# Gathered rows given to TensorE or VectorE by a table of step lengths

**Profile.** How to read it: one execution, slowest core, us unless ns; L and a number is a source line. 1 busy time by engine, 2 the same in 40 slices (tenths; PEclk the granted TensorE clock), 3 DMA queues, 4 the chain that set the end, 5 groups by cost and what they waited for, 6 DMA issues and landing times.

```text
span 1922.5 us, 15799 instructions
## 1 busy us (share of the span) xinstructions
PE 1392.4 (72%) x4730; PEld 772.1 (40%) x4730; DVE 1398.3 (73%) x2989; ACT 506.6 (26%) x1371; POOL 578.9 (30%) x516
## 2 busy tenths in 40 slices
PE   8978865666676889678767589868778676554565
PEld 7766543433433444433334254443344333311121
DVE  2544279799987866594687886487478898898876
ACT  2211123222222222241251222242134122222221
POOL 0000033344442423242243332133234244343551
PEclk9999887878887899889988789979989878878776
DMA  5340298999999999999999999999999999999995
GB/s 195 117 174 2 99 400 344 374 360 406 354 382 418 374 424 423 405 369 421 423 397 423 354 423 425 424 372 382 424 422 400 422 366 391 412 385 405 394 422 211
DMA packets 86948, 688.13 MB, mean 358 GB/s; under 512 B 9664, under 2 KB 9920, under 8 KB 12624
## 3 DMA queue, kind: packets, MB, share of 16 engines
q0 software_dynamic: 73728, 536.90, 68.9%
q1 hardware_dynamic: 13136, 150.21, 18.9%
HBM read 686.03 MB, written 1.05 MB: 357 GB/s over the span
## 4 chain that ended last, share of the span: by engine, by line
DMA 34%; DVE 30%; PE 21%; issue 10%; ACT 3%; POOL 2%; SPq 0%; DVEq 0%; ACTq 0%; POOLq 0%
DMA ring<-peer_uv,idx 32%; PE banks L679 12%; DVE ring L1538 8%; DVE acc L1549 8%; PE banks L953 4%; PE banks L806 3%; DVE cand L1172 2%; POOL ring L656 2%; DVE arena L1172 2%; DMA wbuf<-shared_w_kv 1%; PE banks L817 1%; DVE expert L1422 1%; DVE topi L1350 1%; DVE scores L1353 1%; DVE topi L1359 1%
## 5 line engine op out<-in xcount | busy, mean ns | idle before, releaser
L656 POOL DMA_INDIRECT ring<-peer_uv,idx x512 | 578.7, 1130 | 1310.6 <-DVE acc L1549 901.8
L953 PE MATMUL banks<-ring,diag 128*128 128x512 f32 x1024 | 617.9, 742 | 311.1 <-ACT diag L1139 298.9
L1538 DVE CUSTOM_DVE_ANT_0 ring<-ring,x_rows 128x1024 f32<-128x1024 f32 x512 | 615.4, 1222 | 296.2 <-DMA ring<-peer_uv,idx 291.7
L953 PEld LDWEIGHTS banks<-ring,diag 128*128 128x128 f32 x1024 | 218.3, 231 | 631.6 <-ACT diag L1139 415.8
L1549 DVE SCALAR_TENSOR_TENSOR acc<-ring,wts,acc 128x1024 f32<-128x1024 f32 x252 | 323.3, 1283 | 0.2
L679 PE MATMUL banks<-wbuf,xT 128*128 128x512 f32 x640 | 288.8, 605 | 11.5 <-DMA wbuf<-attn_w_q 5.7
L1132 ACT ACTIVATE gel<-dots 128x2 f32<-128x2 f32 x256 | 51.9, 203 | 829.8 <-DVE dots L1538 829.3
L679 PE MATMUL banks<-xT,wbuf 128*128 128x128 f32 (+1 forms) x1344 | 197.3, 308 | 3.1 <-DMA wbuf<-peer_w_query 1.6
L679 PEld LDWEIGHTS banks<-xT,wbuf 128*128 128x128 f32 x1344 | 184.6, 194 | 22.6 <-issue 10.6
L679 PEld LDWEIGHTS banks<-wbuf,xT 128*128 128x128 f32 x640 | 123.0, 195 | 163.9 <-issue 147.6
L980 ACT ACTIVATE arena<-banks 128x512 f32<-128x512 f32 (+2 forms) x128 | 75.2, 598 | 254.0 <-PE banks L679 159.5
(11 more groups left out here) (144 smaller groups left out, 915.1 us busy)
## 6 DMA issues: line engine op xcount, KB each, us to landing
wbuf<-shared_w_kv SPq DMA_DIRECT2D x24, 2048.0 KB, 12.0
wbuf<-peer_w_query SPq DMA_DIRECT2D x15, 2048.0 KB, 14.0
wbuf<-attn_w_q SPq DMA_DIRECT2D x12, 2048.0 KB, 11.9
wbuf<-dn_w_in SPq DMA_DIRECT2D x8, 2048.0 KB, 8.4
ring<-peer_uv,idx POOLq DMA_INDIRECT x512, 10.1
wbuf<-attn_w_out SPq DMA_DIRECT2D x4, 2048.0 KB, 11.7
ring<-dn_w_out SPq DMA_DIRECT2D x2, 2048.0 KB, 15.6
sub_keys_t<-peer_sub_keys SPq DMA_DIRECT2D x16, 256.0 KB, 8.2
```

Source lines behind the costliest of these rows:

```text
L656: eng.indirect_dma_start(row(q), None, uv_tab[g // 2], bass.IndirectOffsetOnAxis(ap=idx[:, at:at + 1], axis=0))\
L953: ins = eng.matmul(banks[:, c * SLICE:(c + 1) * SLICE], lhsT=diag[:, (turn % DIAGS) * P:(turn % DIAGS + 1) * P], rhs=row(q)[:, D + c * SLI ...
L1538: eng.tensor_tensor_reduce(up, up, xtile(g % 2), 1.0, 0.0, ALU.mult, ALU.add, dots[:, k:k + 1]).then_inc(dotted, 1)
```

**Old kernel.**

| what | value |
|---|---|
| time, median of 3 | 1924.59 us |
| the profiled execution's own time | 1924.26 us |
| its span | 1922.5 us |
| VectorE busy | 1398.3 us (73%) |
| TensorE busy, matmuls | 1392.4 us (72%) |
| bytes moved by DMA | 688.13 MB, mean 358 GB/s |
| of these by the gathers | 536.90 MB |
| highest of the 40 slices | 425 GB/s |

**Reference program.**

```python
def block(xb):                                   # 128 tokens
    qh = (xb @ w_query).reshape(t_blk, PEER_HEADS, 2, PEER_QDIM // 2)
    sc = jnp.einsum('thcd,hckd->thck', qh, sub_keys)
    top_s, top_i = lax.top_k(sc, PEER_TOPK)
    ...
    best_s, pos = lax.top_k(cand_s, PEER_TOPK)
    idx = jnp.take_along_axis(cand_i, pos, axis=-1)
    gate = jax.nn.softmax(best_s, axis=-1)
    u = jnp.take(u_tab, idx, axis=0)
    act = jax.nn.gelu(jnp.einsum('thkd,td->thk', u, xb), approximate=False)
    vsel = jnp.take(v_tab, idx, axis=0)
    return jnp.einsum('thk,thkd->td', gate * act, vsel)
```

**Change tried.** The owner of each row is now worked out when the program is built. `row_owners` walks the places in order and keeps three sums: what the DMA has brought, what TensorE and what VectorE has done, the last two raised to the first at each pair and increased by the table's lengths of the steps placed there. Each row of the pair goes to the engine whose sum would be lower with it. A pair can thus have both rows on one engine; waits, weights and diagonals are counted by owner, and there are 3 diagonals in place of 2.

```diff
-DIAGS = 2
+DIAGS = 3
...
-def rows_done(row):
-
-    return row // 2 + 1
+COST = {
+    "scores": (9.0, 0.0), "query": (8.0, 0.0), "sc": (1.0, 0.0),
+    "top": (0.0, 6.8), "best": (0.0, 5.1), "gates": (0.0, 1.6), "experts": (0.0, 4.5), "shares": (0.0, 0.7),
...
+    "masked": (2.0, 0.0), "after_masked": (0.0, 1.5), "doubled": (2.0, 0.0), "after_doubled": (0.0, 1.5),
...
+    "begun": (14.0, 0.0), "finished": (7.0, 0.0), "normed": (3.8, 10.0), "mixed": (2.2, 0.0),
+    "x2": (2.2, 0.0), "slice": (7.2, 0.0), "rotated": (0.0, 0.9), "turned": (0.7, 0.0),
...
+}
+PAIR_LOAD = 4.9
+SLICE_LOAD = 4.9
+DOTS_COST = 2.3
+ADD_COST = (2.0, 1.25)
+
+def row_owners():
+
+    loaded = tensor = vector = 0.0
+    owners = []
+    for g in range(4):
+        for steps in gather_steps(g):
+            loaded += PAIR_LOAD + SLICE_LOAD * sum(len(step_weights(*st)) for st in steps)
+            tensor = max(tensor, loaded) + sum(COST[st[0]][0] for st in steps)
+            vector = max(vector, loaded) + sum(COST[st[0]][1] for st in steps) + DOTS_COST
+            for _ in range(2):
+                if tensor + ADD_COST[0] <= vector + ADD_COST[1]:
+                    tensor += ADD_COST[0]
+                    owners.append("tensor")
+                else:
+                    vector += ADD_COST[1]
+                    owners.append("vector")
+    return owners
...
+def pair_rows(turn, owner):
+
+    return [row for row in (2 * turn, 2 * turn + 1) if owner_of(row) == owner]
...
                 if q >= RING:
-                    eng.wait_ge(tensor_rows if q % 2 else vector_rows, rows_done(q - RING))
+                    owner = owner_of(q - RING)
+                    eng.wait_ge(tensor_rows if owner == "tensor" else vector_rows, rows_upto(q - RING, owner))
...
+            def add_rows(g, i):            # TensorE
+
+                for q in pair_rows(BATCHES * g + i, "tensor"):
+                    n = rows_upto(q, "tensor")
+                    first = n == (group_rows(g - 1, "tensor") if g else 0) + 1
+                    if first and g:
+                        eng.wait_ge(sums_taken, g)
+                    eng.wait_ge(diag_ready, n)
+                    eng.wait_ge(landed[q % RING], 16 * (q // RING + 1))
+                    at = (n - 1) % DIAGS * P
+                    for c in range(2):
+                        ins = eng.matmul(banks[:, c * SLICE:(c + 1) * SLICE], lhsT=diag[:, at:at + P],
+                                         rhs=row(q)[:, D + c * SLICE:D + (c + 1) * SLICE],
+                                         start=first, stop=n == group_rows(g, "tensor"))
+                    ins.then_inc(tensor_rows, 1)
...
+                for owner in ("vector", "tensor"):            # ScalarE, after the gelu
+                    for q in pair_rows(turn, owner):
+                        e = q % 2
+                        ins = eng.activation(wts[:, k + e:k + e + 1], gel[:, k + e:k + e + 1], ACT.Copy,
+                                             scale=mine[:, e:e + 1])
+                        if owner == "vector":
+                            ins.then_inc(wts_ready, 1)
+                            continue
+                        did(ins)
+                        did.wait()
+                        n = rows_upto(q, "tensor")
+                        if n > DIAGS:
+                            eng.wait_ge(tensor_rows, n - DIAGS)
+                        at = (n - 1) % DIAGS * P
+                        eng.activation(diag[:, at:at + P], ident, ACT.Copy,
+                                       scale=wts[:, k + e:k + e + 1]).then_inc(diag_ready, 1)
...
+            def add_rows(g, i):            # VectorE
+
+                for q in pair_rows(BATCHES * g + i, "vector"):
+                    ...
+                    eng.wait_ge(wts_ready, n)
+                    if n > (group_rows(g - 1, "vector") if g else 0) + 1:
+                        eng.wait_ge(vector_rows, n - 1)
+                        ins = eng.scalar_tensor_tensor(acc[:, :], down, w, acc[:, :], ALU.mult, ALU.add)
+                    else:
+                        ins = eng.tensor_scalar(acc[:, :], down, w, None, ALU.mult)
+                    ins.then_inc(vector_rows, 1)
```

More of the change, by code:

```diff
@@ L312, in free @@
             eng.wait_ge(self.taken_sem[b], before)
-def rows_done(row):
-    return row // 2 + 1
+COST = {
+    "scores": (9.0, 0.0), "query": (8.0, 0.0), "sc": (1.0, 0.0),
+    "top": (0.0, 6.8), "best": (0.0, 5.1), "gates": (0.0, 1.6), "experts": (0.0, 4.5), "shares": (0.0, 0.7),
+    "rows": (3.8, 0.0), "measured": (0.0, 1.8), "scaled_rows": (0.0, 2.9), "shifted": (0.0, 2.7),
+    "keys": (3.0, 0.0), "after_keys": (0.0, 1.4), "scaled": (0.0, 5.0), "betas": (0.6, 0.0),
+    "grams": (1.9, 0.0), "after_grams": (0.0, 1.4), "started": (0.0, 2.6), "flipped": (1.2, 0.0),
+    "masked": (2.0, 0.0), "after_masked": (0.0, 1.5), "doubled": (2.0, 0.0), "after_doubled": (0.0, 1.5),
+    "values": (1.2, 0.0), "after_values": (0.0, 2.7), "carried": (4.0, 0.0), "after_carried": (0.0, 4.4),
+    "targets": (1.0, 0.0), "summed": (1.0, 0.0), "after_summed": (0.0, 1.5), "gated": (0.6, 2.5),
+    "begun": (14.0, 0.0), "finished": (7.0, 0.0), "normed": (3.8, 10.0), "mixed": (2.2, 0.0),
+    "x2": (2.2, 0.0), "slice": (7.2, 0.0), "rotated": (0.0, 0.9), "turned": (0.7, 0.0),
+    "score": (1.0, 0.0), "soft": (0.0, 1.3), "pturn": (0.8, 0.0), "weigh": (1.1, 0.0), "out": (0.0, 0.6),
+    "heads": (0.7, 0.0),
+}
@@ L320, in step_weights, with rows_upto, owner_of, group_rows @@
+OWNERS = []
+def rows_upto(row, owner):
+    if not OWNERS:
+        OWNERS.extend(row_owners())
+    return OWNERS[:row + 1].count(owner)
+def owner_of(row):
+    rows_upto(row, "tensor")
+    return OWNERS[row]
+def pair_rows(turn, owner):
+    return [row for row in (2 * turn, 2 * turn + 1) if owner_of(row) == owner]
+def group_rows(g, owner):
+    return rows_upto(2 * BATCHES * (g + 1) - 1, owner)
 def step_weights(kind, a, b):
@@ L942, in step @@
                     heads(a, b)
[L944 to L957, removed]
+            def add_rows(g, i):
[12 more added lines that the diff above has]
+                    ins.then_inc(tensor_rows, 1)
             for st in opening_steps():
@@ L966, in _ @@
                     if i:
-                        add_row(g, i - 1)
+                        add_rows(g, i - 1)
                     for st in steps:
                         step(*st)
-                add_row(g, BATCHES - 1)
+                add_rows(g, BATCHES - 1)
         @block.scalar
@@ L1133, in row_weights @@
                 did.wait()
[L1134 to L1140, removed]
+                for owner in ("vector", "tensor"):
[14 more added lines that the diff above has]
+                                       scale=wts[:, k + e:k + e + 1]).then_inc(diag_ready, 1)
             def inputs():
@@ L1539, in dot_rows @@
                                              dots[:, k:k + 1]).then_inc(dotted, 1)
[L1541 to L1552, removed]
+            def add_rows(g, i):
+                for q in pair_rows(BATCHES * g + i, "vector"):
+                    n = rows_upto(q, "vector")
+                    k = 2 * (i % PAIRS) + q % 2
+                    w = wts[:, k:k + 1]
+                    down = row(q)[:, D:2 * D]
+                    eng.wait_ge(wts_ready, n)
[5 more added lines that the diff above has]
+                    ins.then_inc(vector_rows, 1)
             for n in range(2):
@@ L1618, in with_residual @@
             def with_residual(g):
-                eng.wait_ge(vector_rows, BATCHES * (g + 1))
+                eng.wait_ge(vector_rows, group_rows(g, "vector"))
                 did(eng.scalar_tensor_tensor(acc[:, :], xtile(g % 2), ALPHA, acc[:, :], ALU.mult, ALU.add))
@@ L1624, in summed_rows @@
             def summed_rows(g):
-                eng.wait_ge(tensor_rows, BATCHES * (g + 1))
+                eng.wait_ge(tensor_rows, group_rows(g, "tensor"))
                 tt(xtile(g % 2), acc[:, :], banks[:, 0:D], ALU.add).then_inc(sums_taken, 1)
@@ L1635, in _ @@
                             summed_rows(g - 1)
-                        add_row(g, i - 1)
+                        add_rows(g, i - 1)
                     elif g:
-                        add_row(g - 1, BATCHES - 1)
+                        add_rows(g - 1, BATCHES - 1)
                         with_residual(g - 1)
@@ L1641, in _ @@
                         step(*st)
-            add_row(3, BATCHES - 1)
+            add_rows(3, BATCHES - 1)
             with_residual(3)
```

**Estimate beforehand.** The prediction took VectorE to bound stage 0 and transfers to bound attention, with stage 3 between. Gains of 30 us in stage 0, 5 each in stages 1 and 2 and 8 in stage 3 gave 1924.6 - 48 = 1877 us, range 1845 to 1908.

**Outcome.** Faster: a run takes 2.5% less time than it did.

The kernel after takes 1874.03 us, median of 4 runs (1871.19 to 1882.13), beside 1924.57 us for the kernel before: a ratio of 0.9747 with a 95% interval of 0.9712 to 0.9782. The profiled execution took 1871.19 us, its span is 1869.4 us.

What follows compares the result with a forecast made beforehand.

Steps and rivals of the forecast that it cites:

- the choice of stage 0 as one that VectorE's adds bound: Stage 0: VectorE busy 367.5 of 428 us, gathers waiting 208.8 us for its adds, so VectorE bounds.
- That 48: Whole kernel: the stages' gains together, 48 us off 1924.6 us.
- 38 us off the engine that bounds, of which I count 30: Stage 0: 30 of VectorE's 64 adds moved at 1.283 us each; some returns as waits for TensorE.
- TensorE's price for a row: TensorE's adds: one add costs two matmuls of 0.742 us; a second add's two matmuls are 1.48 us.
- Stages 1 and 2 give 5 us each, in their ends.: Stages 1 and 2: a gain of 5 us each, placed in the stages' ends.
- a DMA share of 0.99 for a bound on transfers: Attention: DMA share 0.99, so transfers bound and moving adds between engines can bring little.
- 423 GB/s: Stage 0's DMA floor: 134 + 13 MB at near this best-slice rate, about 347 us, so 428 leaves room.
- Stage 3 gives 8.: Stage 3, taken to lie between stage 0 and attention, 378 GB/s in its second half: 8 us gained.
- By the table ... attention's weight slices give VectorE both.: Attention's weight slices: VectorE gets both rows; places with long VectorE steps give TensorE both; no separate size.
- The way to slower: TensorE's queue: two adds ahead of DeltaNet's and attention's steps VectorE awaits; about 1955 us; chance 0.07 slower by over 0.3%.

**Why the total was right and its terms were not.**

The prediction was 1877 us and the kernel took 1874. The direction held, and so did the choice of stage 0 as one that VectorE's adds bound; the sizes of the terms did not. Predicted were 30, 5, 5 and 8 us for the four gather stages, measured 15.0, 9.6, 9.5 and 16.0. That 48 came so near to the 50 measured is luck: the errors cancelled. DeltaNet stands beside stage 0, attention beside 1 and 2, and beside 3 only the choice of experts for the heads to come.

**The main cause.** The gain comes from pairs whose rows both go to TensorE because, by the table, VectorE is in a long step or still behind from one. With only those pairs changed, and one row each everywhere else, the kernel took 1881.7 us, 43 of the 49 us. With only the pairs that go wholly to VectorE changed, it took 1920.4 us, not to be told from before. With one row to each engine throughout, but the new code and three diagonals, it took 1919.46 us.

**Two mechanisms, by stage.** With TensorE's number of rows kept in each stage but spread evenly, the kernel took 1897.31 us. Stage 0 kept its gain (391.5 us, against 392.4 after the change and 407.4 before); stages 1 and 2 together lost 16.6 of 19.1 us. So in stage 0 it is load: VectorE was busy 357.12 of 408 us there and is now busy 316.41. In stages 1 and 2 it is placement at equal load: TensorE has 62 of 128 rows where it had 64, VectorE's busy time does not fall (324.12 to 328.92 us in stage 1), and what changes is how long rows hold their slots. In stage 1 gathers waited 297.3 us for adds of either engine before, 287.8 with the rows spread evenly and 261.4 with the table. In stage 3 it is load again, and the end: between its first and last gather, spreading the rows evenly kept 8.7 of 11.5 us. Behind the last gather VectorE had waited 7.17 us for TensorE's last row, which stood behind a norm step in TensorE's queue; with the last pair given to VectorE that wait is gone, with the rows spread evenly it was 9.68 us.

**The step that was mis-sized most: "38 us off the engine that bounds, of which I count 30".** 36 of VectorE's 64 adds moved in stage 0 rather than the 30 estimated; VectorE's busy time there fell by 40.7 us, and 15 us came out, not 30. The prediction took an engine that is busy seven eighths of a stage for one that sets it nearly one to one. It also read TensorE's price for a row as two matmul records, 1.48 us, where the trace holds four, 2.41 us of busy time (617.9 / 256): the adds took 45.5 us more of TensorE in this stage (150.3 to 195.8), more than VectorE was relieved of. TensorE took the wait over: gathers waited 208.8 us for VectorE's adds before, and 165.0 us for TensorE's after, where those had cost 20.8 us. A stretch of the timeline shows how. TensorE's next DeltaNet step waited 5.15 us for VectorE, TensorE's adds stood behind it in the same queue, and a gather waited 7.18 us for them. That is one place, and it is not shown how much of the stage such places make up. What the runs do show is that neither engine's load alone bounds the stage now: with TensorE adding half of each row, 64 us less of its time, stage 0 fell by 4.7 us; with VectorE dotting half of each row, 69 us less, by 13.3 us.

**"Stages 1 and 2 give 5 us each, in their ends."** They gave 9.6 and 9.5, and not in their ends: from the first gather of stage 1 to its 113th, the kernel after was already 10.4 us faster. The prediction took a DMA share of 0.99 for a bound on transfers that no change of owners could move, and showed the gathers' waits for stage 0 only; in stage 1 they waited 271.0 us for VectorE's adds, longer than in stage 0. The share went from 0.99 to 1.00 while the rate rose from 405 to 414 GB/s. Measured as the prediction measured stage 0, against 423 GB/s, stage 1 had 458 - 405 x 458 / 423 = 19.5 us of room (an estimate from these rates). The Trainium skill, "DMA: Bandwidth & Descriptors", section "Where 436 GB/s comes from", puts the ceiling of the SBUF ports at 435 GB/s; the highest slice here, 426 GB/s, lies below it, and no run here shows whether the ports set it.

**"Stage 3 gives 8."** It gave 16.0, and the prediction gave no working for its 8. 11.5 of them lie between the stage's first and last gather, where TensorE has 83 rows in place of 64, and 3.7 behind the last gather, where the wait for TensorE's last row fell away; the prediction did not look at that end.

**"By the table ... attention's weight slices give VectorE both."** That is what the table does, and it was hardly where the gain lay: with the pairs given to VectorE put back to one each, stage 1 took 448.2 us, as after the change (448.8), and stage 2 452.8 (449.3). Of the pairs given to VectorE, the one whose effect is seen is the program's last: with only these pairs changed, stage 3 took 335.0 us, 6.3 less than before, without the wait at the end.

**The way to slower** was two adds in TensorE's queue ahead of steps whose results VectorE awaits. It did not come: VectorE's waits for TensorE's matmuls in stage 0 rose only from 1.1 to 5.3 us. The queue did cost, the other way round: the adds stood behind TensorE's steps. How much of the 15 us missing in stage 0 that explains is not shown.

Left open: what the 7 us between 1881.7 and 1874 are (the intervals overlap), and the 5 us that the new code brings with unchanged owners.

**What to carry to other kernels.**

When two engines can free a buffer, give each item to the one that is not about to enter a long step. Here the same numbers of rows took 1897.31 us spread evenly and 1874.03 us placed by the table; by the profiles some 6 of these 23 us lie at the program's end, behind the last gather, so look also at what stands ahead of the very last item. Moving work off an engine that was busy 88% of a stage did not return it one to one here (40.7 us moved, 15 came out): before counting on it, look at what the other engine's queue holds in front of the moved work, and on whom that waits. In a transfer-heavy stage, read the room left from GB/s against the best slice and from the gathers' waits; here a stage with a share of 0.99 still gave 9.6 us.

**What the runs showed of the hardware.**

More work made TensorE's single matmul faster. In stage 0 TensorE's busy time rose from 260.15 us of 408 to 297.80 of 393 and the granted clock from 0.82 to 0.88. The other kernels fit: with 56 rows on TensorE in that stage the clock was 0.79, with 108 rows 0.90, and with the same 100 rows spread evenly 0.89. Over the kernel the mean record of a 128x512 fp32 matmul of the adds fell from 742 to 682 ns. From 480 to 500 us of the kernel after, at a granted clock of 1.00 (2.4 GHz), the mean was 592 ns; from 1770 to 1790 us of the kernel that adds half of each row, at 0.50 (1.2 GHz), 1141 ns. With half the adds taken away the clock went the other way, to 0.78 in stage 0, and the mean over the kernel to 870 ns:

```profile
L1016 PE MATMUL banks<-ring,diag 128*128 128x512 f32 x614 | 452.2, 870 | 320.0 <-ACT diag L1210 316.8
```

So 1228 of these records cost 655.6 us and 614 cost 452.2 us, more than two thirds for half the number. A smaller part of that is overlap: at 592 ns a record, four in a row took 1.88 us and two 1.02 us. The Trainium skill, "TensorE: Matmul & The Clock Gate", part 1, section "What's actually happening", says that "the default state is throttled, and activity releases the throttle"; these runs agree, with 0.88 and 0.78 for the same stage.
